# Scan of the odd mixer in two pairs of groups, with norms and turns of the first pair beside the second

### What is the reference?

```python
def odd_mixer(u, w_in, conv_w, conv_b, dt_bias, a_log, d_skip, out_norm_w, w_out):
    proj = (u @ w_in).astype(jnp.float32)
    z, xbc, dt = jnp.split(proj, [C_D_INNER, C_D_INNER + C_XBC], axis=-1)   # 2048, 3072, 32 columns
    xbc = jax.nn.silu(causal_dwconv(xbc, conv_w) + conv_b)
    xs, b_in, c_in = jnp.split(xbc, [C_D_INNER, C_D_INNER + C_GROUPS * C_STATE], axis=-1)
    ...
    dt = jax.nn.softplus(dt + dt_bias)
    a = -jnp.exp(a_log) * dt
    y = ssd_chunked_scan(xs * dt[..., None], a, b_in, c_in) + d_skip[:, None] * xs
    y = y.reshape(bsz, seq, C_D_INNER) * jax.nn.silu(z)
    y = rmsnorm(y.reshape(bsz, seq, C_GROUPS, C_D_INNER // C_GROUPS), out_norm_w.reshape(C_GROUPS, -1))
    return (y.reshape(bsz, seq, C_D_INNER) @ w_out).astype(u.dtype)
```

### Which lines change?

The 16 steps are put in another order: all chunks of groups 0 and 1, and then all chunks of groups 2 and 3. Both halves of a step's decay differences are now made by ACT; VectorE made one of them. VectorE does its two products with the mask after the state and the output of the step before, no longer ahead of them. GpSimd scales inputs three steps ahead of their use, the first three before the scan (xd and xe have moved to memory that is free then), and leaves xe out in the last chunk. From step 11 on a side line takes the norms of groups 0 and 1 and turns and splits their 8 blocks; those of groups 2 and 3 follow after the scan, their turns beside the first products with w_out. The turned blocks now lie in place of the gated output and of xs. The 32 columns of dt are computed transposed, in 24 matmuls of 512 columns and 4 turns, where there were 96 of 32 columns. The load of the norm's row waits for the end of the scan.

```diff
...
-        self.xd, self.xe = ([piece(k) for k in y] for y in ((4, 6, 8), (5, 7, 9)))
+        near = [x[:, k * 512:(k + 1) * 512] for x, n in ((M.SP, 4), (M.WR, 2)) for k in range(n)]
+        self.xd, self.xe = near[0:3], near[3:6]
         self.y = [piece(k) for k in (10, 11, 12)]
...
+        self.YS = M.sm(16).rearrange("p (c g) -> p c g", c=4)
+        hi, lo = (M.ARr[:, y:y + 8192].rearrange("p (c d) -> p c d", c=4) for y in (0, 8192))
+        self.YO = [[y[:, :, f * P:(f + 1) * P] for f in range(16)] for y in (hi, lo)]
+        self.dtT = M.scr[4][0:32, :]
...
@@ -1688,7 +1695,10 @@
 def decay_dve(q, M, O, n):
     e = q.e
-    yield from softplus_dve(q, O.DT, O.s1, O.s2, O.s3, "sp_o", n, [("dt", n, 3)])
+    q.wait_ge("dt_t", n)
+    e.tensor_tensor(O.D3, M.ps("dt_t", n)[:, 0:128].rearrange("p (c h) -> p c h", c=4),
+                    M.rp(R_ODT, 32).unsqueeze(1).broadcast_to((P, 4, 32)), ALU.add).then_inc(*q.up("dt", n))
+    yield from softplus_dve(q, O.DT, O.s1, O.s2, O.s3, "sp_o", n, [("dt", n)])
     yield
     q.wait_ge("sp_o", n, "sp")
     q.wait_ge("dc_a", n, "e32")
@@ -1715,7 +1725,32 @@
     q.e.activation(O.ED, O.ED, ACT.Exp).then_inc(*q.up("dc_a", n, "ed"))
+def steps_pe(q, M, n, x, ring):
+    q.advance()
+    t = q.tile
+    q.tile += 1
+    wh, wl = M.weights(t)
+    b, old = M.take(("acc", n, "dt"), ring.next(), ("dt_a", n))
+    bank = M.banks[b][0:32, :]
+    q.wait_ge("w_lo", t)
+    if old:
+        q.wait_ge(*old)
+    for k in range(8):
+        q.e.matmul(bank, wh[:, k, :], x[0][:, k, :], start=(k == 0), stop=False)
+        q.e.matmul(bank, wh[:, k, :], x[1][:, k, :], start=False, stop=False)
+        mm = q.e.matmul(bank, wl[:, k, :], x[0][:, k, :], start=False, stop=(k == 7))
+    mm.then_inc(*q.up("acc", n, "dt", also=(("w_used", t),)))
 def decay_pe(q, M, O, n, ring):
+    b, old = M.take(("dt_t", n), ring.next(), ("dt", n))
+    q.wait_ge("dt_a", n)
+    if old:
+        q.wait_ge(*old)
+    for c in range(4):
+        mm = q.e.transpose(M.banks[b][:, c * 32:(c + 1) * 32], O.dtT[:, c * P:(c + 1) * P], M.IDN[0:32, 0:32])
+    mm.then_inc(*q.up("dt_t", n))
     yield from softplus_idle()
     yield
     yield
...
-SSD = [(c, g) for c in range(4) for g in range(4)]
+SSD = [(c, 2 * pair + g) for pair in range(2) for c in range(4) for g in range(2)]
...
+                b, old = M.take(("s_br", x, hh), ring.next(), ("s_a", x, "mt", hh))
                 if old:
                     q.wait_ge(*old)
...
                 q.wait_ge(*old)
-                q.wait_ge("s_d", x1 - 4, "h")
+                q.wait_ge("s_d", x1 - 2, "h")
                 e.matmul(M.banks[b1][:, :], O.CT[:, g, c * P:(c + 1) * P], O.HS[:, g, :], start=True,
...
@@ -1783,6 +1818,10 @@
                     mm = e.matmul(M.banks[b0][:, ys], M.scr[(2 * x1 + i) % 4][:, y * P:(y + 1) * P], O.xd[x1 % 3][:, ys],
                                   start=True, stop=True)
                 mm.then_inc(*q.up("s_y", x1, hh))
+        if x == 10:
+            q.along(early_pe(q, M, O, n, ring))
+        elif x > 10:
+            q.advance(2)
...
-            q.wait_ge("s_br", x, 1)
-            if x > 1:
-                q.wait_ge("s_y", x - 2, 1)
-            for y in range(4):
-                k = h8 + 4 + y
-                ins = e.activation(mt[:, y * P:(y + 1) * P], M.ps("s_br", x, 1)[:, y * P:(y + 1) * P], ACT.Relu,
-                                   bias=O.AC[:, k:k + 1], scale=-1.0)
-            ins.then_inc(*q.up("s_a", x, "mt"))
-            q.wait_ge("s_a", x, "mt")
-            e.activation(mt, mt, ACT.Exp, scale=-1.0).then_inc(*q.up("s_a", x, "e", 1))
-            mt = M.scr[(2 * x + 1) % 4]
-            q.wait_ge("s_d", x, "mt")
-            e.activation(mt, mt, ACT.Exp, scale=1.0).then_inc(*q.up("s_a", x, "e", 0))
-        if 0 < x < 5:
+            for i, hh in enumerate((1, 0)):
+                mt = M.scr[(2 * x + i) % 4]
+                q.wait_ge("s_br", x, hh)
+                if x > 1:
+                    q.wait_ge("s_y", x - 2, hh)
+                for y in range(4):
+                    k = h8 + hh * 4 + y
+                    ins = e.activation(mt[:, y * P:(y + 1) * P], M.ps("s_br", x, hh)[:, y * P:(y + 1) * P], ACT.Relu,
+                                       bias=O.AC[:, k:k + 1], scale=-1.0)
+                ins.then_inc(*q.up("s_a", x, "mt", hh))
+                q.wait_ge("s_a", x, "mt", hh)
+                e.activation(mt, mt, ACT.Exp, scale=-1.0).then_inc(*q.up("s_a", x, "e", hh))
+        if 0 < x < 17 and SSD[x - 1][0] == 0:
             x1 = x - 1
             q.wait_ge("s_y", x1, 0)
             if x1 >= 3:
                 q.wait_ge("s_g", x1 - 3, "z")
             e.copy(O.y[x1 % 3], M.ps("s_y", x1)[:, :]).then_inc(*q.up("s_a", x1, "y"))
+        if x == 10:
+            q.along(early_act(q, M, O, n))
+        elif x > 10:
+            q.advance(2)
...
             e.tensor_tensor(cb, M.ps("s_cb", x)[:, 0:P], M.TRI, ALU.mult).then_inc(*q.up("s_d", x, "cb"))
-            q.wait_ge("s_a", x, "e", 1)
-            q.wait_ge("s_d", x, "cb")
-            mt = heads(M.scr[2 * x % 4])
-            cb4 = cb.unsqueeze(1).broadcast_to((P, 4, P))
-            e.tensor_tensor(mt, mt, cb4, ALU.mult).then_inc(*q.up("s_d", x, "m", 1))
-            mt = M.scr[(2 * x + 1) % 4]
-            q.wait_ge("s_br", x, 0)
-            if x > 1:
-                q.wait_ge("s_y", x - 2, 0)
-            for y in range(4):
-                k = h8 + y
-                ins = e.tensor_scalar(mt[:, y * P:(y + 1) * P], M.ps("s_br", x, 0)[:, y * P:(y + 1) * P],
-                                      O.AC[:, k:k + 1], 0.0, ALU.subtract, ALU.min)
-            ins.then_inc(*q.up("s_d", x, "mt"))
-            q.wait_ge("s_a", x, "e", 0)
-            e.tensor_tensor(heads(mt), heads(mt), cb4, ALU.mult).then_inc(*q.up("s_d", x, "m", 0))
...
                 e.tensor_tensor(y, M.ps("s_y", x1)[:, :], y, ALU.add).then_inc(*q.up("s_d", x1, "y"))
+        if x < 16:
+            q.wait_ge("s_d", x, "cb")
+            for i, hh in enumerate((1, 0)):
+                mt = heads(M.scr[(2 * x + i) % 4])
+                q.wait_ge("s_a", x, "e", hh)
+                e.tensor_tensor(mt, mt, cb.unsqueeze(1).broadcast_to((P, 4, P)), ALU.mult).then_inc(*q.up("s_d", x, "m", hh))
+        if x == 10:
+            q.along(early_dve(q, M, O, n))
+        elif x > 10:
+            q.advance(2)
...
-    q.wait_ge("acc", n, "z3", 3)
+    q.wait_ge("j_nb", n - 1, 3, 0)
     q.wait_ge("sp_o", n, "sp")
     q.wait_ge("dc_a", n, "ed")
     q.wait_ge("c_ev_a", n, 18)
     q.wait_ge("c_ev_d", n, 19)
-    for x in range(17):
-        if x < 16:
-            c, g = SSD[x]
-            xd, xe, xs = O.xd[x % 3], O.xe[x % 3], O.XS[:, c, g * 512:(g + 1) * 512]
-            if x > 2:
-                q.wait_ge("s_y", x - 3, 0)
-            e.tensor_tensor(by8(xd), by8(xs), of_heads(O.DT, c, g), ALU.mult).then_inc(*q.up("s_g", x, "xd"))
-            q.wait_ge("s_g", x, "xd")
+    def scaled(x):
+        c, g = SSD[x]
+        xd, xe, xs = O.xd[x % 3], O.xe[x % 3], O.XS[:, c, g * 512:(g + 1) * 512]
+        if x > 2:
+            q.wait_ge("s_y", x - 3, 0)
+        e.tensor_tensor(by8(xd), by8(xs), of_heads(O.DT, c, g), ALU.mult).then_inc(*q.up("s_g", x, "xd"))
+        q.wait_ge("s_g", x, "xd")
+        if c < 3:
             e.tensor_tensor(by8(xe), by8(xd), of_heads(O.ED, c, g), ALU.mult).then_inc(*q.up("s_g", x, "xe"))
-        if x:
-            x1 = x - 1
-            c, g = SSD[x1]
-            xs, y = O.XS[:, c, g * 512:(g + 1) * 512], O.y[x1 % 3]
-            e.tensor_tensor(by8(xs), by8(xs), M.rp(R_DSK + g * 8, 8).unsqueeze(2).broadcast_to((P, 8, 64)),
-                            ALU.mult).then_inc(*q.up("s_g", x1, "xk"))
-            if c:
-                q.wait_ge("s_d", x1, "y")
-            else:
-                q.wait_ge("s_a", x1, "y")
-            q.wait_ge("s_g", x1, "xk")
-            e.tensor_tensor(y, y, xs, ALU.add).then_inc(*q.up("s_g", x1, "y"))
-            zz = O.Z[:, c, g * 512:(g + 1) * 512]
-            q.wait_ge("z_a", n, 3, 3)
-            q.wait_ge("s_g", x1, "y")
-            e.tensor_tensor(zz, zz, y, ALU.mult).then_inc(*q.up("s_g", x1, "z"))
+        e.tensor_tensor(by8(xs), by8(xs), M.rp(R_DSK + g * 8, 8).unsqueeze(2).broadcast_to((P, 8, 64)),
+                        ALU.mult).then_inc(*q.up("s_g", x, "xk"))
+    for x in range(3):
+        scaled(x)
+    for x in range(16):
+        c, g = SSD[x]
+        xs, y = O.XS[:, c, g * 512:(g + 1) * 512], O.y[x % 3]
+        q.wait_ge("s_d" if c else "s_a", x, "y")
+        q.wait_ge("s_g", x, "xk")
+        e.tensor_tensor(y, y, xs, ALU.add).then_inc(*q.up("s_g", x, "y"))
+        zz = O.Z[:, c, g * 512:(g + 1) * 512]
+        q.wait_ge("z_a", n, 3, 3)
+        q.wait_ge("s_g", x, "y")
+        e.tensor_tensor(zz, zz, y, ALU.mult).then_inc(*q.up("s_g", x, "z"))
+        if x < 13:
+            scaled(x + 3)
+def scan_mean(q, M, O, n, pair):
+    q.wait_ge("s_a", 8 * pair + 7, "sq")
```

(182 more changed lines are left out.)

### What does the profiler show before the change?

The page is one execution under the profiler, slowest core; times in us unless marked ns, Lnnn a source line. Parts: engine busy times, 40 slices in busy tenths (PEclk is TensorE's granted clock), DMA queues, the critical chain, the costliest instruction groups (busy, mean ns, idle before and its releaser), DMA issues.

```text
span 3843.4 us, 45239 instructions
## 1 busy us (share of the span) xinstructions
PE 3678.0 (96%) x18784; PEld 3090.4 (80%) x18784; DVE 1684.6 (44%) x2962; ACT 1383.6 (36%) x2387; POOL 281.1 (7%) x254
## 2 busy tenths in 40 slices
PE   7999998999999999998799999898999998899999
PEld 6888878888888888887588888777888877678887
DVE  3332456453334333645733324675433247654332
ACT  3322463342233224434432324345432244444221
POOL 0000003300000000004500000120000001100000
PEclk9999999999999999999799999988999999799999
DMA  4332311033333333321023332210233322003332
GB/s 134 99 94 88 96 53 42 23 99 99 94 96 102 94 99 89 96 76 44 1 88 106 98 99 84 57 45 1 83 99 94 99 68 62 23 23 94 95 97 88
DMA packets 235979, 299.31 MB, mean 78 GB/s; under 512 B 10240, under 2 KB 180352, under 8 KB 235776
## 3 DMA queue, kind: packets, MB, share of 16 engines
q1 hardware_dynamic: 235632, 295.71, 25.6%
q10 hardware_dynamic: 144, 0.72, 0.1%
HBM read 294.29 MB, written 2.10 MB: 77 GB/s over the span
## 4 chain that ended last, share of the span: by engine, by line
PE 82%; DVE 11%; ACT 5%; issue 1%; POOL 1%; DMA 0%; SPq 0%; DVEq 0%; ACTq 0%; POOLq 0%
PE ps L322 13%; PE ps L324 13%; PE ps L323 13%; PE ps L358 7%; PE ps L360 6%; PE ps L359 6%; PE ps L589 3%; PE ps L591 3%; PE ps L590 3%; PE ps L906 2%; PE ps L871 2%; PE ps L1181 2%; PE ps L892 1%; PE ps L653 1%; PE ps L655 1%
## 5 line engine op out<-in xcount | busy, mean ns | idle before, releaser
L322 PE MATMUL ps<-r_X,r_WS 128*128 128x512 f32 x2208 | 863.3, 391 | 5.3 <-DVE f_AR L807 2.3
L275 DVE TENSOR_TENSOR r_WS<-f_W,r_WS 128x1024 fp32r<-128x1024 f32 (+2 forms) x561 | 652.0, 1202 | 489.6 <-ACT r_WS L266 489.6
L324 PE MATMUL ps<-r_X,r_WS 128*128 128x512 f32 x2208 | 859.6, 389 | 0.0
L323 PE MATMUL ps<-r_X,r_WS 128*128 128x512 f32 x2208 | 859.1, 389 | 0.0
L266 ACT CAST r_WS<-f_W 128x1024 fp32r<-128x1024 f32 (+2 forms) x561 | 549.5, 1027 | 404.9 <-DMA f_W<-in_ffn_w_down 203.9
L322 PEld LDWEIGHTS ps<-r_X,r_WS 128*128 128x128 f32 x2208 | 414.6, 188 | 91.3 <-DVE f_AR L807 3.1
L324 PEld LDWEIGHTS ps<-r_X,r_WS 128*128 128x128 f32 x2208 | 414.4, 188 | 86.3
L323 PEld LDWEIGHTS ps<-r_X,r_WS 128*128 128x128 f32 x2208 | 414.7, 188 | 84.9
L734 DVE TENSOR_TENSOR f_AR<-ps,f_AR 128x512 f32<-128x512 f32 x132 | 91.3, 691 | 801.6 <-PE ps L324 760.4
L721 ACT CAST r_AR<-f_AR 128x512 fp32r<-128x512 f32 x132 | 81.9, 620 | 801.6 <-DVE f_AR L734 801.6
L358 PE MATMUL ps<-r_WS,r_AR 128*128 128x512 f32 x688 | 268.4, 390 | 5.3 <-DVE r_AR L2603 2.9
(11 more groups left out here) (349 smaller groups left out, 5056.9 us busy)
## 6 DMA issues: line engine op xcount, KB each, us to landing
f_W<-in_ffn_w_gate SPq DMA_DIRECT2D x88, 512.0 KB, 3.8
f_W<-in_ffn_w_up SPq DMA_DIRECT2D x88, 512.0 KB, 3.8
f_W<-in_ffn_w_down SPq DMA_DIRECT2D x88, 512.0 KB, 3.7
f_W<-in_w_gate_up SPq DMA_DIRECT2D x88, 512.0 KB, 3.5
f_W<-in_w_down SPq DMA_DIRECT2D x44, 512.0 KB, 3.7
f_W<-in_odd_w_in SPq DMA_DIRECT2D x40, 512.0 KB, 3.7
f_W<-in_even_w_in SPq DMA_DIRECT2D x24, 512.0 KB, 3.8
f_W<-in_w_in SPq DMA_DIRECT2D x20, 512.0 KB, 3.7
```

The costliest lines, as they stand in the source:

```text
L275: q.e.tensor_tensor(l, M.raw_of(t), h.bitcast(F32), ALU.subtract).then_inc(*q.up("w_lo", t))
L322: q.e.matmul(bank, wh[:, k - k0, js], x[0][:, k, :], start=(k == 0), stop=False)
L323: q.e.matmul(bank, wh[:, k - k0, js], x[1][:, k, :], start=False, stop=False)
L324: mm = q.e.matmul(bank, wl[:, k - k0, js], x[0][:, k, :], start=False, stop=(k == nk - 1))
```

### What were the times without the change?

| what | value |
|---|---|
| median of 3 runs | 3844.58 us (3841.82 to 3849.46) |
| the profiled execution's own time | 3845.24 us |
| its span | 3843.4 us |
| busy: TensorE, VectorE, ScalarE, GpSimd | 3678.0, 1684.6, 1383.6, 281.1 us |
| mean granted clock of TensorE, as a share of full | 0.975 |
| first matmul of the scan, first matmul with w_out | 1767.19, 1914.46 us |

### Did it help?

The kernel after takes 3793.11 us, median of 4 runs (3792.49 to 3793.89), beside 3846.09 us before (3841.82 to 3849.46, 4 runs).

The account below looks back on a forecast made before the run. VectorE was taken to bound the scan's long middle stretch and GpSimd the third; 10 (middle) + 5 (first and third) + 12 (behind the scan) + 2 (dt) + 2 (clock) = 31 us, so 3814 us, 8 times in 10 within 3799 to 3829.

Parts of the forecast that it names:

- the stretch behind the scan: From the scan's end to the first product with w_out: the 23.9 us stretch stops being a wait, saving about 12 us.
- the dt product: Ahead of the scan: the reshaped product of the dt columns was put at 2 us gained, without a row of its own.
- The turns that still follow: Behind the scan: half the turns, some 7 us of TensorE, still follow, but beside products with w_out.
- The 5 us of waiting for split weights: At the first products with w_out: only one tile of w_out is split by then, so 5 us of waiting is allowed.
- forecast 15 us: In the scan: about 10 us gained in the middle stretch and 5 us more in the first and third.
- 2 us of clock: TensorE's granted clock, kept up by a denser scan, was put at 2 us gained.
- steps of 7 us: Middle of the scan: steps of 8.22 us become about 7 us, VectorE still the bound, its products slowed by a busy GpSimd.
- "some work": Early norms and turns in the scan: their work was subtracted from the 5 us of the first and third stretches, unsized.
- 10 and 5 us: In the scan: 10 us from moving the decay difference to ACT, 5 us from GpSimd scaling three steps ahead.
- The strongest way to a slower end: Last six steps: ACT's ordered queue and the side line make engines wait, 10 us a step, w_out weights late; near 3856 us.

### Why the prediction had the direction right and its sizes wrong

The prediction said faster, by 31 us, to 3814 us; the kernel takes 3793.1 us, 53 us less than before (ratio 0.9863, 0.9846 to 0.988). The direction was right, and so was the mechanism of the stretch behind the scan; the sizes of that stretch (12 us) and of the dt product (2 us) were wrong, and the time lies below the range of 3799 to 3829 us. The gain has no single source. Put back one at a time in the kernel after, the waiting of norms and turns for the scan's end costs 17.1 us, the old dt product 16.0 us, half of the decay differences on VectorE 13.1 us, and GpSimd's old order 6.3 us. With all four put back the kernel takes 3832.6 us, so these four give 39.5 us together and the rest of the change about 12 us. The two largest parts, the stretch behind the scan and the dt product, are the two that the prediction had too small.

**The dt product: forecast 2 us, measured 12 to 14 us.** This is the step that failed most. The prediction gave it 2 us "without a row of its own", and looked for a loss of clock in the scan and behind it alone. In the kernel before, 96 matmuls of 32 columns start every 0.11 us; from 1686 us on the granted clock is 0.50 (1.2 of 2.4 GHz), they go on every 0.21 us, and z1 (the next block of products, 512 columns wide) still runs at half speed until 1702.5 us. From the first dt matmul to the scan's start it took 84.6 us, and 72.6 us with 24 matmuls of 512 columns, at a clock of 1.00 throughout. With the old dt product alone put back, the same stretch took 86.2 us, with the clock at 0.50 from 1686 to 1706 us. Rows to see it were there: windows of the kernel before show a clock of 0.78, 0.50 and 0.87 in three stretches of 10 us in which TensorE is busy all the time and the scan hasn't begun.

**The stretch behind the scan: forecast 12 us, measured 24.7 us, less what the side line costs in the scan.** The mechanism was right, three sizes were not. The stretch was taken from 1890.5 us on, 23.9 us long; TensorE had done its last matmul of the scan at 1885.7 us, so that 28.8 us were there, of which 0.6 are left. The turns that still follow were put at 7 us, from instructions timed at half clock; at full clock they take 3.5 us. The 5 us of waiting for split weights did not come: in the kernel after no weights were split between 1743 and 1868 us, and yet the first 48 products with w_out, two tiles of weights, ran from 1862.2 to 1873.4 us without a wait. So two tiles lay split before the scan began, not one, and TensorE was busy for all of the first 12.5 us of those products. With norms and turns put back behind the scan, the stretch measured 28.2 us again, at a mean clock of 0.64.

**The scan: forecast 15 us and 2 us of clock, measured 11.5 us.** The forecast of steps of 7 us with VectorE as the bound was near in size and half right in cause. In the first pair of groups GpSimd bounds the step at 6.5 us on average, where it had been 8.2 us; in the second the chain runs over ACT for some 12 us and then over VectorE. The prediction asked only for "some work" of the early norms and turns in the scan; without that side line the scan is 98.5 us, with it 107.9 us, so it costs 9.4 us. Seen so, the steps themselves gained more than forecast (119.3 to 98.5 us, 20.8 us): the decay difference on ACT 10.0 us and scaling three steps ahead 3.4 us, each put back alone, 9.8 us for both, where 10 and 5 us were forecast, and 11.0 us from the new orders of the next paragraph. So the sum of the scan came near the measured 11.5 us by luck: the side line's 9.4 us and the 11.0 us that no term priced nearly cancel. The clock in the scan was 0.97 for 0.92; what that alone is worth no run shows.

**The order of VectorE's work was not priced at all.** With dt product, norms and turns, decay differences and GpSimd's order all put back, the new orders (steps by pairs, mask products behind the sums of the step before, no xe in the last chunk) still shorten the scan from 119.3 to 108.3 us. A step, in the second pair, went from 8.22 to 6.91 us, 1.2 us of it in the two mask products (1.59 and 0.95 us to 0.60 and 0.72 us), whose operands both lie in SBUF. In the kernel before, the first of them starts right behind the sum that releases GpSimd's two products: 0.22 us behind the start of a GpSimd product of 1.27 us, it takes 1.59 us, where in the first step, beside an idle GpSimd, it took 0.69 us. In the kernel with the four parts put back it starts 0.1 us ahead of a GpSimd product, takes 0.68 us, and it is GpSimd's that takes 1.48 us. The Trainium skill, page "SBUF — State Buffer", section "SBUF: two separate sides", says that a VectorE instruction with two SBUF inputs and a GpSimd instruction that reads SBUF contend for a shared pair of ports, which the one that starts first holds for its whole instruction while the other is blocked. By that rule, a product that starts just behind a GpSimd instruction waits for all of it; the traces agree, in order and in size. That the collision makes the 1.2 us was read from the times side by side; no run moved the mask products alone, nor the order of the steps. And this gain belongs to the kernel with the four parts put back: in the kernel after, where both decay differences are ACT's and the two mask products follow each other closely, the 32 mask products take 1.19 us each on average, 1.12 us in the kernel before and 0.90 us with the difference back on VectorE. So half of what that move takes off VectorE (17.9 us) is lost again in these products (37.4 for 28.8 us).

**The strongest way to a slower end**, late weights and every engine waiting on every other in the last six steps of 10 us each, didn't happen as a whole. The side line put 8.0 us on the chain at one place, four scalings in a row on VectorE. The step with them took 15.0 us from one pair of mask products to the next, and TensorE's clock was 0.50 there from 1840 to 1845 us, after 5 us in which it was busy for 0.8. The steps around it took 5.2 to 8.2 us, and weights for w_out did not come late.

The earlier start of the products with w_out (52.2 us) less the later turns (3.5 us) accounts for 48.7 us of the 51.3 us between the two traces. Another 1.1 us is gained in the products with w_out, which took 44.8 us from the first to the last before and take 47.2 us with the turns among them; before, TensorE waited 0.9 us there for splits. The remaining 1.5 us lie outside the stage: the distance between the two traces goes from 49.9 us at 2000 us to 48.2 and to 51.4 us at the end, in work that is the same in both.

### What carries over to other kernels?

Before a change is priced, read the granted clock in short windows along the whole stretch that it touches: a run of narrow matmuls (here 96 of 32 columns) showed TensorE as fully busy at half speed and slowed what came after it, and swapping operands so that the wide side streams made 24 matmuls at full speed of it. Work that waits behind a serial stage is worth moving beside it even when it isn't free there: 9.4 us in the scan and 3.5 us after it bought 27.6 us. When two engines bound a stage within half a microsecond of each other (6.5 and 7.05 us a step here), unloading one gives little more than the difference. And look at how long an instruction's neighbours take with it between them: moved off, it can leave them slower (28.8 to 37.4 us here for 32 products).

### What did the runs show that was not expected?

- The granted clock fell in a run of narrow matmuls though TensorE was busy in every window: 1.00 from 1680 to 1684 us, 0.50 from 1686 to 1702 us, and 1.00 again from 1704 us in the kernel before, whose 32-column matmuls ran from 1681.7 to 1698.5 us and 512-column ones from there on. With the old dt product alone put back it was 0.50 from 1686 to 1706 us, with the wide matmuls from 1700.8 us on.
- A VectorE product of 128x512 with both operands in SBUF took 0.68 us in some places and up to 1.76 us in others, with GpSimd busy; one of 128x1024 took 1.22 us on average with the norms behind the scan and 1.64 us with half of them in it.
- Costs of single parts did not add up: 10.0 and 3.4 us in the scan singly were 9.8 us together, where both load the same steps, and all four costs add up to 52.5 us, where together they were 39.5 us.
